# The forget gates' running total carried in the first token's row of each tile's sums

## What was changed

The product of the whole newer tile with `upto_r` goes. Instead, VectorE adds the first row of the last tile's sums (the later tokens of that tile and all newer tiles) and the logarithm of that tile's first token, and writes the total over row 0 of the present tile's logarithms. The triangle `carry_r` has ones in the whole of row 0, so that one product sums the tile's later tokens and the total. The first token's own logarithm is needed nowhere else in these sums; ScalarE takes it a second time, into `first`, ahead of the tile's. The total between the two states is turned to a column by four one-column products in place of two products, a masked copy and a reduction. The high copy (`high_logs`) moves behind the second `probs` in even steps and behind the last `high_probs` in odd ones, and waits for the row.

```diff
@@ setup
-        self.upto_r, self.ones = sb("upto_r", [P, P], F32R), sb("ones", [P, P])
+        self.ones = sb("ones", [P, P])
+        self.carry_r = sb("carry_r", [P, P], F32R)
...
-        nc.vector.tensor_tensor(c.upto_r[:], c.ones[:], c.later[:], ALU.subtract).then_inc(c.dve_made, 1)
+        nc.vector.tensor_copy(c.carry_r[:], c.later[:]).then_inc(c.dve_made, 1)
+        dve.wait_ge(c.dve_made, 4)
+        nc.vector.tensor_copy(c.carry_r[0:1, :], c.ones[0:1, :]).then_inc(c.dve_made, 1)
...
@@ ScalarE
             if s < EARLIER:
                 act.wait_ge(f_done, s + 1)
                 act.wait_ge(lnf_lo_done, s)
+                if s >= 2:
+                    act.wait_ge(carried, s - 1)
+                nc.scalar.activation(first[0:1, s % 2], f[0:1, :], ACT.Ln).then_inc(first_done, 1)
                 nc.scalar.activation(lnf[:], f[:], ACT.Ln).then_inc(ln_done, 1)
...
             act.wait_ge(total_ready, 1)
-            nc.scalar.activation(totals[:].rearrange("p h e -> p (h e)"), e_ps[:], ACT.Exp).then_inc(total_read, 1)
+            nc.scalar.activation(between[:], e_ps[:, 0:HH], ACT.Exp).then_inc(total_read, 1)
...
                 act.wait_ge(e_ready, s)
+                if s >= 1:
+                    act.wait_ge(carried, s)
                 nc.scalar.copy(lnf_hi[:, s % 2], lnf[:]).then_inc(lnf_hi_done, 1)
...
                 probs(h, 0)
                 exponent(s - 1)
+                probs(h, 1)
                 if s > 0:
                     high_logs(s)
-                probs(h, 1)
...
                     exponent(s - 1)
-                high_logs(s)
                 if s == EARLIER - 1:
                     cut_hi(nc, act, c, OUT0, (2,))
                 high_probs(h, 4, 5)
+                high_logs(s)
@@ VectorE
-        def decay_between():
-
-            dve.wait_ge(total_read, 1)
-            nc.vector.tensor_tensor(totals[:], totals[:], c.ident[:].unsqueeze(1).broadcast_to([P, HH, P]), ALU.mult).then_inc(between_step, 1)
-            dve.wait_ge(between_step, 1)
-            nc.vector.tensor_reduce(between[:], totals[:], AX.X, ALU.add).then_inc(between_step, 1)
+        def carry_total(s):
+
+            if 1 <= s < EARLIER:
+                dve.wait_ge(e_done, s)
+                dve.wait_ge(first_done, s)
+                so_far = first[0:1, (s - 1) % 2]
+                if s == BETWEEN:
+                    nc.vector.tensor_tensor(so_far, e_ps[0:1, :], so_far, ALU.add).then_inc(carried, 1)
+                else:
+                    dve.wait_ge(ln_done, s + 1)
+                    nc.vector.tensor_tensor(lnf[0:1, :], e_ps[0:1, :], so_far, ALU.add).then_inc(carried, 1)
...
                 inputs(s)
                 score(h, 5)
-                if s == BETWEEN + 1:
-                    decay_between()
+                carry_total(s)
...
                 if s == EARLIER - 1:
                     cut_lo(nc, dve, c, OUT0, (1,))
+                carry_total(s)
                 low_probs(h, 4, 5)
@@ TensorE
             if 0 <= s < EARLIER:
                 pe.wait_ge(lnf_lo_done, s + 1)
+                fresh = s in (0, BETWEEN)
                 if s == BETWEEN:
                     pe.wait_ge(total_read, 1)
                 elif s >= 1:
                     pe.wait_ge(e_done, s)
-                    all_of_tile(s - 1)
-                nc.tensor.matmul(e_ps[:], c.later_r[:], lnf_hi[:, s % 2], start=s in (0, BETWEEN), stop=False, skip_group_check=True)
-                nc.tensor.matmul(e_ps[:], c.later_r[:], lnf_lo[:, s % 2], start=False, stop=True, skip_group_check=True).then_inc(e_ready, 1)
-
-        def all_of_tile(s):
-
-            for part in (lnf_hi, lnf_lo):
-                m = nc.tensor.matmul(e_ps[:], c.upto_r[:], part[:, s % 2], start=False, stop=False, skip_group_check=True)
-            return m
+                after = c.later_r if fresh else c.carry_r
+                nc.tensor.matmul(e_ps[:], after[:], lnf_hi[:, s % 2], start=True, stop=False)
+                nc.tensor.matmul(e_ps[:], after[:], lnf_lo[:, s % 2], start=False, stop=True).then_inc(e_ready, 1)
 
         def total_between():
 
-            pe.wait_ge(e_done, BETWEEN)
-            all_of_tile(BETWEEN - 1).then_inc(total_ready, 1)
+            pe.wait_ge(carried, BETWEEN)
+            for h in range(HH):
+                m = nc.tensor.matmul(e_ps[:, h:h + 1], first[0:1, (BETWEEN - 1) % 2, h * P:(h + 1) * P], c.ones[0:1, 0:1], start=True, stop=True)
+            m.then_inc(total_ready, 1)
```

More of the change, by code:

```diff
@@ L940, in _ @@
         nc.vector.tensor_tensor(c.one_less[:], c.lb[:], c.lb[:], ALU.subtract).then_inc(lb_step, 1)
-        dve.wait_ge(c.dve_made, 7)
+        dve.wait_ge(c.dve_made, 8)
         output_gate(0)
@@ L1132, in second_pass @@
     ss, rstd_sq = sb("ss", [P, OWN, CW]), sb("rstd_sq", [P, OWN])
-    totals, between = sb("totals", [P, HH, P], over="p", skip=4 * (ROW_AT[1] + S)), sb("between", [P, HH])
+    first, between = sb("first", [1, 2, BANK], over="p", skip=4 * (ROW_AT[1] + S)), sb("between", [P, HH])
     x = arena.put("a_x", [P, OWN, DM], over="x_raw")
@@ L1160, in second_pass @@
          "t_hi", "t_lo", "pv_done", "o_copied", "fold_ready", "folded", "recip_done", "fin"))
-    total_ready, total_read, newer_read, between_step = (sem(n) for n in ("total_ready", "total_read", "newer_read", "between_step"))
+    first_done, carried, total_ready, total_read, newer_read = (sem(n) for n in (
+        "first_done", "carried", "total_ready", "total_read", "newer_read"))
     (s0_done, s1_done, rec_ready, rec_squared, rec_summed, rec_root, mixed, mt_ready, mt_hi_done, mt_lo_done, x_in, w2_in, added,
@@ L1515, in newer_state @@
             dve.wait_ge(s1_done, HH)
-            dve.wait_ge(between_step, 2)
+            dve.wait_ge(total_read, 1)
             for h in range(HH):
@@ L1855, in down @@
                 m.then_inc(c.down_ready, 1)
-        pe.wait_ge(c.dve_made, 7)
+        pe.wait_ge(c.dve_made, 8)
         for s in range(EARLIER):
```

## What the kernel has to compute

```python
f = lb + (1.0 - lb) * sigmoid(f_pre)
log_f = log(f)
k = 1.0 - f
def step(state, inp):                       # one chunk of tokens after another
    qb, kb, vb, lfb = inp
    b = cumsum(lfb, axis=2)
    ...
    b_last = b[:, :, -1:, :]
    new_state = (exp(b_last[:, :, 0, :])[..., None] * state
                 + einsum('bhsk,bhsv->bhkv', kb * exp(b_last - b), vb))
```

## Baseline

| | |
|---|---|
| median time | 791.58 us (3 runs, 789.34 to 826.51) |
| the profiled execution's own time | 786.34 us |
| its span on the slowest core | 784.6 us |
| TensorE busy | 747.0 us (95%) |
| VectorE / ScalarE / GpSimd busy | 476.6 / 383.7 / 153.9 us (61% / 49% / 20%) |
| second pass's tile steps | about 334 to 565 us |
| the four sums' products there | `later_r` 14 pairs, `upto_r` 13 pairs |
| TensorE busy in 390 to 420 us | 30.00 of 30.00 us, granted clock 1.00 |

### One profiled run, no edit

One profiled execution on the slowest core, in us unless ns is written; L12 is line 12 of the kernel. 1 busy time (PEld: TensorE's weight loads), 2 busy tenths in 40 slices (PEclk: granted clock), 3 DMA queues, 4 the chain that ended last, 5 costly groups with the idle time before them and its releaser, 6 DMA issues.

```text
span 784.6 us, 11320 instructions; the slowest of 8 cores (778.4 to 784.6 us)
## 1 busy us (share of the span) xinstructions
PE 747.0 (95%) x4415; PEld 649.0 (83%) x4415; DVE 476.6 (61%) x712; ACT 383.7 (49%) x544; POOL 153.9 (20%) x198
## 2 busy tenths in 40 slices
PE   5979699999999978999999999999999999999998
PEld 4868599998989866778888878888878999888996
DVE  5568556878686656475546464654768766644631
ACT  4457145353533332557555565656644755544430
POOL 1012227342424110231323132131310000000000
PEclk9989699999999997999999999999999999999999
DMA  8695566364546394538453551616145887666621
GB/s 234 191 270 161 121 188 174 122 161 135 148 135 148 101 271 120 153 104 218 142 143 79 150 127 48 160 42 175 54 134 165 237 242 218 204 171 188 187 54 53
DMA packets 57828, 120.31 MB, mean 153 GB/s; under 512 B 4016, under 2 KB 32944, under 8 KB 55856
## 3 DMA queue, kind: packets, MB, share of 16 engines
q1 hardware_dynamic: 57776, 119.59, 55.0%
HBM read 104.83 MB, written 14.75 MB: 152 GB/s over the span
## 4 chain that ended last, share of the span: by engine, by line
PE 79%; DVE 9%; POOL 2%; issue 1%; DMA 1%; ACT 1%; SPq 0%; DVEq 0%; POOLq 0%; ACTq 0%
PE banks L102 18%; PE banks L104 17%; PE banks L103 17%; PE banks L1833 4%; PE banks L1830 4%; PE banks L1832 4%; DVE w_lo L227 2%; PE banks L1731 2%; PE banks L1745 2%; PE banks L496 2%; PE banks L1752 2%; POOL p_qrs L690 1%; DMA x_raw<-in_x_t 1%; PE banks L1698 1%; PE banks L1722 1%
## 5 line engine op out<-in xcount | busy, mean ns | idle before, releaser
L102 PE MATMUL banks<-w_hi,x_hi 128*128 128x512 f32 (+1 forms) x632 | 230.0, 364 | 7.5 <-DVE p_v_stage L877 3.2
L104 PE MATMUL banks<-w_hi,x_lo 128*128 128x512 f32 (+1 forms) x632 | 224.1, 355 | 0.0
L103 PE MATMUL banks<-w_lo,x_hi 128*128 128x512 f32 (+1 forms) x632 | 224.0, 354 | 0.0
L102 PEld LDWEIGHTS banks<-w_hi,x_hi 128*128 128x128 f32 x632 | 122.1, 193 | 24.6 <-issue 4.0
L104 PEld LDWEIGHTS banks<-w_hi,x_lo 128*128 128x128 f32 x632 | 121.6, 192 | 17.4
L103 PEld LDWEIGHTS banks<-w_lo,x_hi 128*128 128x128 f32 x632 | 122.0, 193 | 14.9
L227 DVE TENSOR_TENSOR w_lo<-raw,w_hi 128x1024 fp32r<-128x1024 f32 x80 | 95.0, 1221 | 39.6 <-ACT w_hi L220 39.5
L220 ACT CAST w_hi<-raw 128x1024 fp32r<-128x1024 f32 x80 | 81.1, 1048 | 42.5 <-DMA raw<-in_weights 31.4
L282 ACT CAST x_hi<-x_raw 128x1024 fp32r<-128x1024 f32 (+1 forms) x34 | 33.9, 997 | 105.1 <-DVE x_raw L269 103.9
L287 DVE TENSOR_TENSOR x_lo<-x_raw,x_hi 128x1024 fp32r<-128x1024 f32 (+1 forms) x34 | 47.8, 1408 | 9.3 <-ACT x_hi L282 9.2
L1252 POOL TENSOR_TENSOR a_kd<-a_key,a_kd 128x512 f32<-128x512 f32 x14 | 18.1, 1293 | 145.6 <-ACT a_kd L1299 145.6
(11 more groups left out here) (241 smaller groups left out, 1550.1 us busy)
## 6 DMA issues: line engine op xcount, KB each, us to landing
raw<-in_weights SPq DMA_DIRECT2D x104, 512.0 KB, 5.9
x_raw<-in_x_t SPq DMA_DIRECT2D x30, 512.0 KB, 6.1
p_x_tok<-in_x_tok SPq DMA_DIRECT2D x16, 512.0 KB, 6.9
keys<-p_turned SPq DMA_DIRECT2D x16, 512.0 KB, 4.0
a_cb<-gate_sums SPq DMA_DIRECT2D x8, 1024.0 KB, 7.8
kst<-keys SPq DMA_DIRECT2D x14, 512.0 KB, 6.3
values<-p_v_stage SPq DMA_DIRECT2D x16, 256.0 KB, 3.5
a_v_raw<-values SPq DMA_DIRECT2D x4, 1024.0 KB, 11.2
```

The costliest lines, as they stand in the source:

```text
L102: nc.tensor.matmul(out, l_hi, r_hi, start=first, stop=False)
L103: nc.tensor.matmul(out, l_hi, r_lo, start=False, stop=False)
L104: return nc.tensor.matmul(out, l_lo, r_hi, start=False, stop=last)
```

## Measured

Change in run time: +0.71%.

The changed kernel took 796.35 us (median of 6 runs, 795.41 to 799.16) against 791.49 us for the kernel before on the same chip: ratio 1.0071, 95% interval 1.0048 to 1.0094. In all six runs of the changed kernel the first four cores (die 0) were granted somewhat less clock than the others (0.959 to 0.974 against 0.974 to 0.984) and held the slowest core.

A forecast was written before the change was run, and what follows sets the result against it. TensorE was taken to bound the kernel from about 334 to 565 us. Terms -2.8 (odd steps), +1.0 (even steps) and +3.0 (last tile) gave about +1 us or no change: 792.5 us, range 785 to 799, within 2% at 0.95.

The forecast's parts named there:

- The sign: Whole kernel: about +1 us, or no change; slower by over 2% given 0.03, faster by over 2% 0.02.
- opposite case: One-row logarithm cheap or its chain has room: all pairs before the last tile count, about 2.5 us sooner, 789 us.
- both chains: First row's logarithm ahead of the state products, and last tile's sums waiting for VectorE's row: TensorE waits for both.
- The odd steps: Chain to the state products has more slack there, so six pairs of products saved bring 2.8 us.
- the five even steps: First row's logarithm makes state products start about 0.2 us later instead of 0.47 us earlier; five steps add 1.0 us.
- the middle step: The even step in the middle, where the total between the two states is turned: about even.
- the last tile: Sums wait for VectorE's row and its copies, starting 4 us later at 558.1; 0.8 given back, about 3 us left.
- the second one: One of the five even steps: state products start about 0.2 us later than in the kernel before.

## Review

### Why the prediction held in its range but was too small

The prediction gave 792.5 us, about 1 us more than before, in a range of 785 to 799. The time was 796.35, 4.9 us more. The sign was right and the time lies in the range. The range says little for the working, though: it is wide enough to hold the prediction's own opposite case, 789 us. What speaks for the working is that both chains it named were found in the trace; their costs were put too low. The odd steps were put at -2.8 us and brought -1.6, the five even steps were put at +1.0 and took +1.5, the middle step was put at nothing and took +0.8, and the last tile was put at +3.0 and took +3.8 (sums on the seventh core, from the rows told below).

**The main cause.** The change took about 5 us of work from TensorE (twelve pairs of 0.47 us, less the 0.5 us by which the total between the two states got dearer), but put two pieces of work on other engines into chains that TensorE waits for, and those waits cost more than that. With the first tile's sums to the end as the measure, the stage grew from 450.0 to 454.0 us. With the last tile's row added first on VectorE and copied at once on ScalarE, it was 450.7 us; with the second logarithm replaced by a copy behind the exponential, 450.8; with both, 447.9. The two moves account for 6.1 us, and with both the change is a gain of 2.1 us in this stage (time ratio 0.9982, 0.9961 to 1.0002).

**The last tile.** The prediction: the row's addition waits behind VectorE's weight cut, the sums start at 558.1 instead of 554.16, and about 3 us stay. The chain ran as read, with 3.0 us of idle at the sums. What was missed is the clock. Behind this idle the granted clock fell from 1.00 to 0.50, so TensorE ran at 1.2 GHz from about 559.5 to 562.5 us. From the start of the sums to the next state products it took 9.21 us (558.64 to 567.85) where the kernel before took 8.66 (554.16 to 562.82), although a pair of 0.47 us and an idle of 0.31 us were gone: 1.3 us for the slow stretch. With the row first on VectorE the wait was 0.3 us, the clock stayed at 1.00, and from group to group of state products the last tile took 9.94 us in place of 13.36: 2.7 us less wait and the 1.3 us of the clock, less a wait of 0.6 us for the probabilities. The Trainium skill, "TensorE: Matmul & The Clock Gate", section "HAM oscillation — how this bites in real kernels", says that a long idle gap puts the array back to half rate, so that the next work starts cold; this trace agrees on the half rate (0.50 behind the idle of 3.0 us), but not on the start: the first two products behind the idle still ran 0.23 us apart, as at a clock of 1.00. From the state products of the tile before to those of the last one the wait and the clock made 3.8 us (9.56 to 13.36), not 3.0.

**The even steps.** The prediction: a one-row logarithm costs as much as one of 128 rows, 0.63 us, the room before the state products is 0.43 us, so an even step is 0.2 us longer in place of 0.47 shorter. That mechanism was right. The one-row logarithm took 0.63 us, the next one began 0.53 us behind it, and the four plain even steps (of 17.70 us, from one group of state products to the next) took 17.86. The Trainium skill, "VectorE: DVE Perf Modes", section "The TRN2 errata — SBUF-src ops pay a fixed extra latency per instruction", prices a ScalarE operation by a fixed part and its elements along the row, with no term for partitions; the 1x512 and the 128x512 logarithm, 0.63 us each, agree.

**The odd steps.** The prediction: six pairs bring 0.47 us each, 2.8 us. Five odd steps got shorter by 0.35 to 0.49 us, 1.9 us in all, because a wait also slows what follows it: after a wait the state products hold TensorE for 0.92 us (395.00 to 395.92) and without one for 0.81 (393.76 to 394.57), and this falls into the odd step. The one odd step that had followed a wait already in the kernel before gained the full 0.49 (17.63 to 17.14). The sixth did not gain at all but took 0.28 us longer: in the last tile step ScalarE's weight cuts stand ahead of the exponential too, and the logarithm pushed it behind TensorE's arrival, with a wait of 0.48 us. That term was mis-sized by 1.2 us.

**The middle step and the second one.** These were put at even and at 0.2 us, and each grew by 0.8 us. In the middle step the four one-column products that turn the total were taken as cheaper than the pair of 0.47 us. TensorE runs them as eight, and they hold it from 452.40 to 453.38 us, where the pair had taken 451.60 to 452.11 (timeline, TensorE, the changed kernel, with the weight loads of the eight):

```profile
452.25 0.22 PE L1763 MATMUL banks<-a_pt_hi,a_vcat 128*64 128x128 f32 x1
452.40 0.96 PEld L1697 LDWEIGHTS banks<-ones,a_first 1*128 1x128 f32 x8
452.40 1.05 PE L1697 MATMUL banks<-ones,a_first 1*128 1x1 f32 x8
453.38 0.50 PE L1730 MATMUL banks<-kst,q 128*128 128x512 f32 x1
```

That is not all of it. From one group of state products to the next the middle step took 18.72 us before (446.49 to 465.21) and 19.50 now (447.18 to 466.68), but 18.98 with both moves (445.84 to 464.82), where the one-column products stay and the second logarithm is gone:

```profile
465.21 1.16 PE L1698 MATMUL banks<-a_v,a_kd 128*128 128x128 f32 x8 [0.70 <-POOL a_kd L1252]
466.68 1.16 PE L1709 MATMUL banks<-a_v,a_kd 128*128 128x128 f32 x8 [0.71 <-POOL a_kd L1256]
464.82 1.16 PE L1721 MATMUL banks<-a_v,a_kd 128*128 128x128 f32 x8 [0.43 <-POOL a_kd L1256]
```

So 0.5 of the 0.8 us is the logarithm again, and 0.3 us stays with the new way of turning the total. The logarithm alone, added to the kernel before, made the same step 19.25 us. The prediction put this step at even without a working.

In the second step GpSimd's low part moved later and ran beside VectorE's scaling of the input, which took 2.21 us where it had taken 1.21, and all that follows on VectorE came later. With the second logarithm replaced by a copy this step still took 15.56 us (15.23 before, 16.05 now), so this delay is about 0.3 of the 0.8 us; no run moved the low part alone.

```profile
345.36 1.29 POOL L1261 TENSOR_TENSOR a_lnf_lo<-a_lnf,a_lnf_hi 128x512 fp32r<-128x512 f32 x1 [7.36 <-ACT a_lnf_hi L1321]
345.52 2.21 DVE L270 TENSOR_TENSOR x_raw<-x_raw,x_w 128x1024 f32<-128x1024 f32 x1
```

On the seventh core the groups of state products, one per tile, give the whole sum: second step +0.8, middle +0.8, four even steps +0.65, five odd steps -1.9, last odd step +0.3, last tile +3.8, together +4.4, where the stage there grew by 4.3 (450.0 to 454.3).

**Where the 5 us of work went.** Even with both moves only 2.1 us came out. In that kernel an even and an odd step together are 0.71 us shorter (17.70 + 17.51 before, 17.35 + 17.15 now), not 0.94. The even step's room of 0.43 us caps what TensorE can gain there, and the state products, which again come as early as the key allows, hold it for 0.91 us in place of 0.81. Two waits of 0.6 and 0.4 us for the decayed key, one of 0.8 us at the last tile's sums and one of 0.6 us behind them for the probabilities (0.3 before) are left.

**What stays open.** On the four cores without the lower clock the stage grew by 4.0 us, which in 788 to 791 us of a run is a ratio of 1.005, at the lower part of the measured interval, 1.0048 to 1.0094. But in each of the six runs the slowest core was among the first four, whose clock was lower and whose stage took 455.7 to 458.5 us in the profile. How much of the measured 4.9 us is that clock, and whether the change brought it about, is not shown: the changed kernel was not run again beside the four kernels that tried its parts, none of which shows that clock in its profile.

### What to carry to other kernels

Work taken from the busiest engine is worth at most the room that its next wait leaves: read for each place how long before its use the last operand is ready (here 0.43 us against 0.47 us saved) before counting the saving. When work moves to idle engines, ask where in their programs it stands and who waits behind it; the same row made no wait in the other odd steps and one of 3 us in the last, where a weight cut stood ahead of it and too little of TensorE's work lay between. Moving two operations in their programs brought 6.1 us of the stage, more than the about 5 us of products that the change took out.

### What the runs showed of the hardware

- An idle of 3.0 us on TensorE was followed by a granted clock of 0.50 from about 559.5 to 562.5 us, which cost about 1.3 us beyond the wait; the first two products behind the idle still ran at 1.00. Idles of 0.4 to 1.1 us in the same stage left it at 1.00.
- A group of eight state products that had to wait held TensorE for 0.92 us, one that did not for 0.81 us.
- One column is no cheaper in proportion: eight one-column fp32 products took 0.98 us (452.40 to 453.38), and their weight loads cover 0.96 us of it; two float32r products of 512 columns took 0.47.
- VectorE's 128x1024 scaling and GpSimd's 128x512 low part slow one another, but only one of them pays: in the second step the scaling took 2.21 us against 1.21 and the low part its 1.29; two tiles later, where both overlap again, the low part took 2.67 us and the scaling 1.20.

```profile
379.49 2.67 POOL L1261 TENSOR_TENSOR a_lnf_lo<-a_lnf,a_lnf_hi 128x512 fp32r<-128x512 f32 x1 [3.65 <-ACT a_lnf_hi L1321]
379.80 1.20 DVE L270 TENSOR_TENSOR x_raw<-x_raw,x_w 128x1024 f32<-128x1024 f32 x1
```
